# Down weights of experts 1 to 30: one 4 MB transfer in place of two of 2 MB

**Profile.** How to read it: one execution, slowest core, us unless ns; L and a number is a source line. 1 busy time by engine, 2 the same in 40 slices (tenths; PEclk the granted TensorE clock), 3 DMA queues, 4 the chain that set the end, 5 groups by cost and what they waited for, 6 DMA issues and landing times.

```text
span 1194.9 us, 14532 instructions
## 1 busy us (share of the span) xinstructions
PE 1144.9 (96%) x5679; PEld 543.8 (46%) x5679; DVE 404.1 (34%) x704; ACT 300.9 (25%) x484; POOL 37.7 (3%) x90
## 2 busy tenths in 40 slices
PE   7999999989999999999999999999989999999995
PEld 5889699863333333333333333333333333333332
DVE  5445684623222313232333222222222231313134
ACT  6752543432111111112111111111111111111113
POOL 2005300000000000000000000000000000000000
PEclk9999999989999999999999999999999999999999
DMA  9930435498999999999999999999999999999993
GB/s 358 339 158 1 196 142 210 190 390 357 423 428 428 429 429 427 428 428 430 428 428 428 429 428 430 428 426 429 428 430 429 428 426 429 428 430 428 427 425 142
DMA packets 35471, 445.01 MB, mean 372 GB/s; under 512 B 4116, under 2 KB 4692, under 8 KB 7664
## 3 DMA queue, kind: packets, MB, share of 16 engines
q1 hardware_dynamic: 25840, 319.56, 64.1%
q10 hardware_dynamic: 8496, 121.66, 23.9%
q0 software_dynamic: 1104, 3.35, 0.7%
HBM read 440.83 MB, written 3.73 MB: 372 GB/s over the span
## 4 chain that ended last, share of the span: by engine, by line
PE 94%; another core or an unknown queue 2%; DVE 2%; ACT 1%; DMA 1%; issue 0%; SPq 0%; DVEq 0%; ACTq 0%
PE ps L455 39%; PE ps L469 19%; PE ps L332 15%; PE ps L432 7%; PE ps L462 3%; PE ps L476 2%; PE ps L477 2%; PE ps L438 2%; PE ps L447 1%; ACT roundedA L323 1%; DMA regionB<-in_w_mk 1%; PE ps L1802 1%; PE ps L1814 1%; PE ps L444 1%; PE ps L1588 0%
## 5 line engine op out<-in xcount | busy, mean ns | idle before, releaser
L455 PE MATMUL ps<-regionB,regionP 128*64 128x512 f32 x1024 | 239.3, 611 | 12.9 <-DMA regionB<-in_w_up 12.9
L455 PE MATMUL ps<-regionA,regionP 128*64 128x512 f32 x1024 | 226.1, 598 | 7.6 <-DMA regionA<-in_w_up 6.8
L469 PE MATMUL ps<-regionD,regionP 128*64 128x512 f32 x992 | 225.0, 595 | 0.0
L753 DVE TENSOR_TENSOR regionP<-ps,regionP 128x512 f32<-128x512 f32 x32 | 22.1, 692 | 394.2 <-PE ps L438 394.2
L455 PEld LDWEIGHTS ps<-regionA,regionP 128*64 128x64 f32 x1024 | 72.1, 137 | 150.2 <-issue 138.0
L455 PEld LDWEIGHTS ps<-regionB,regionP 128*64 128x64 f32 x1024 | 69.4, 139 | 146.7 <-issue 130.7
L469 PEld LDWEIGHTS ps<-regionD,regionP 128*64 128x64 f32 x992 | 68.4, 137 | 129.0 <-issue 128.8
L747 DVE SCALAR_TENSOR_TENSOR roundedP<-regionP,roundedP 64x512 fp32r<-64x512 f32 x62 | 43.8, 746 | 158.4 <-ACT roundedP L629 158.4
L650 ACT ACTIVATE regionP<-ps 128x512 f32<-128x512 f32 x31 | 18.5, 597 | 288.2 <-PE ps L432 288.2
L432 PE MATMUL ps<-regionP 128*64 128x512 f32 x384 | 89.8, 603 | 1.2 <-DVE regionP L713 1.2
L783 DVE TENSOR_TENSOR regionP<-ps,regionP 128x1024 f32<-128x1024 f32 (+1 forms) x48 | 58.6, 1220 | 88.7 <-PE ps L477 85.1
(11 more groups left out here) (298 smaller groups left out, 1115.9 us busy)
## 6 DMA issues: line engine op xcount, KB each, us to landing
regionA<-in_w_up SPq DMA_DIRECT2D x64, 2048.0 KB, 43.5
regionB<-in_w_up SPq DMA_DIRECT2D x64, 2048.0 KB, 45.3
regionD<-in_w_down ACTq DMA_DIRECT2D x58, 2048.0 KB, 15.2
regionD<-in_w_down SPq DMA_DIRECT2D x4, 2048.0 KB, 19.1
regionD<-in_w_mv SPq DMA_DIRECT2D x4, 1024.0 KB, 20.7
regionD<-in_w_out SPq DMA_DIRECT2D x4, 1024.0 KB, 10.7
regionD<-in_w_mq SPq DMA_DIRECT2D x4, 1024.0 KB, 4.7
regionD<-in_w_mo SPq DMA_DIRECT2D x4, 1024.0 KB, 4.8
```

What stands on the lines that cost most here:

```text
L455: ins = pe.matmul(ps[64 * half:64 * half + 64, n_, :], XTe[:, k % 4, k // 4, :], w[:, k, 1024 * half + 512 * n_:1024 * half + 512 * n_ + 512],
L469: ins = pe.matmul(ps[64 * n_:64 * n_ + 64, at_bank, :], rows[:, k, :], w[:, k, 512 * n_:512 * n_ + 512], start=(k == 0), stop=(k == KT - 1))
```

**Old kernel.**

- time, median of 3: 1196.32 us
- span of the profiled execution (its page gives no time of its own beside it): 1194.9 us
- TensorE matmul busy: 1144.9 us (96%)
- VectorE / ScalarE busy: 404.1 us (34%) / 300.9 us (25%)
- moved by DMA: 445.01 MB, 372 GB/s over the span
- up chunk, 2 MB, median from issue to landing: 43.5 us (A), 45.3 us (B)
- down half, 2 MB, median from issue to landing: 15.2 us (ScalarE's queue), 19.1 us (SyncE's)

**Computes.**

```python
def expert_block(args):
    eid, tk, wt = args
    xb = t[tk]
    uu = xb @ w_up[eid] + b_up[eid]                     # w_up[e]: 1024 x 2048, 8 MB
    glu = jnp.minimum(uu[:, :D_FF], SWIGLU_LIMIT)
    lin = jnp.clip(uu[:, D_FF:], -SWIGLU_LIMIT, SWIGLU_LIMIT)
    act = glu * jax.nn.sigmoid(SWIGLU_ALPHA * glu) * (lin + 1.0)
    yb = act @ w_down[eid] + b_down[eid]                # w_down[e]: 1024 x 1024, 4 MB
    return yb * wt[:, None].astype(yb.dtype)
```

**Change tried.** The two halves become one transfer with a run of 32 KB for each partition, issued when both halves of the buffer have been multiplied. TensorE waits for the whole transfer before the first half of the product. Expert 30's transfer moves behind the last up chunk of expert 31 on SyncE's queue. Expert 0 still loads two halves, and expert 31 its three pieces. The same edit in the blocks for overflowing experts is left out here, and so is TensorE's there.

```diff
@@ moe_sync
-            def down_30(c_):
-
-                sp.wait_ge(S("down_done"), (E - 2) * 2 - 1 + c_)
-                sp.dma_start(wdn[:, 4 * c_:4 * c_ + 4, :], down_src(E - 2)[:, 4 * c_:4 * c_ + 4, :]
-                             ).then_inc(S(f"down_in{c_}"), 16)
+            def down_30():
+
+                sp.wait_ge(S("down_done"), (E - 2) * 2)
+                sp.dma_start(wdn, down_src(E - 2)).then_inc(S("down_in0"), 16)
 
             def one(e, h, pair, first, last):
                 if isinstance(e, int) and e + 2 >= E:
                     return
                 for c_ in range(4):
-                    if isinstance(e, int) and e == E - 3 and c_ == 3:
-                        down_30(0)
                     sp.wait_ge(S("up_done"), e * 4 + c_ + 1)
                     sp.dma_start((upA, upB)[h][:, 2 * c_:2 * c_ + 2, :], up_src(e + 2)[:, 2 * c_:2 * c_ + 2, :]
                                  ).then_inc(S(f"up{'AB'[h]}_in{c_}"), 16)
             over_experts(sp, one)
-            down_30(1)
+            down_30()
@@ moe_tensor
             def down(e, c_):
 
-                pe.wait_ge(S(f"down_in{c_}"), (e + 1) * 16)
+                if c_ == 0:
+                    pe.wait_ge(S("down_in0"), (e + 1) * 16)
+                elif isinstance(e, int) and e == 0:
+                    pe.wait_ge(S("down_in1"), 16)
                 down_product(pe, wdn, 4 * c_, 4).then_inc(S("down_done"), 1)
@@ moe_act
-                    def load_down(c_):
-                        act.dma_start(wdn[:, 4 * c_:4 * c_ + 4, :], down_src(e)[:, 4 * c_:4 * c_ + 4, :]
-                                      ).then_inc(S(f"down_in{c_}"), 16)
-                    behind = isinstance(e, int) and e >= E - 2
-                    if not behind:
-                        act.wait_ge(S("down_done"), e * 2 - 1)
-                        load_down(0)
                     act.wait_ge(S("down_done"), e * 2)
-                    if not behind:
-                        load_down(1)
+                    if not (isinstance(e, int) and e >= E - 2):
+                        act.dma_start(wdn, down_src(e)).then_inc(S("down_in0"), 16)
                     rows_read(e - 1, 1 - h, (e - 1) * 2)
```

More of the change, by code:

```diff
@@ L413, in moe_sync @@
                     sp.wait_ge(S("down_done"), (E + e * (NBLK - 1)) * 2)
-                    for c_ in range(2):
-                        sp.dma_start(wdn[:, 4 * c_:4 * c_ + 4, :], down_src(e)[:, 4 * c_:4 * c_ + 4, :]
-                                     ).then_inc(S(f"down_in{c_}"), 16)
+                    sp.dma_start(wdn, down_src(e)).then_inc(S("down_in0"), 16)
                 sp.wait_ge(S("up_done"), E * NBLK * 4)
@@ L600, in moe_tensor @@
                     for c_ in range(2):
-                        if b == 1:
-                            pe.wait_ge(S(f"down_in{c_}"), (E + e) * 16)
+                        if b == 1 and c_ == 0:
+                            pe.wait_ge(S("down_in0"), (E + e) * 16)
                         down_product(pe, wdn, 4 * c_, 4).then_inc(S("down_done"), 1)
```

**Predicted.** The prediction took the DMA engines to set the expert stage's pace. 3.9 us for the tail plus about 1 for slow matmuls, less 2 to 3 from the rate, gave about +2.5 us: 1198.8 us, between 1193.5 and 1203.5.

**After the run.** The edit hardly moved the run time (+0.34%).

The changed kernel takes 1199.61 us (median of 5, 1199.25 to 1201.56) against 1196.05 us: ratio 1.0034, 95% interval 1.0023 to 1.0044. The span of the profiled execution went from 1194.9 to 1197.5 us.

A forecast was written before the change was run, and what follows sets the result against it.

The forecast's parts named there:

- the tail: Expert 30's first down product: its 4 MB lands near 1164.2 us, so TensorE stalls 3.9 us with nothing hiding it.
- The term for slow matmuls: Behind expert 30's stall: 16 matmuls run slower, as after an earlier stall, costing about 1 us, up to 1.8.
- A later landing of the down weights is absorbed: Middle of the expert stage: waiting for whole down transfers costs nothing, since the transfers stay back to back.
- The gain in rate: Expert stage: 32 KB runs and 30 fewer transfers speed the loads, giving back 2 to 3 us, at most 7.

**Why the prediction was right, and where its terms were not.**

The forecast was 1198.8 us, slower as the likeliest outcome; 1199.61 us was measured.

**The main cause is the tail, and it is shown.** The prediction said that expert 30's down weights, loaded as one transfer behind expert 31's last up chunk, would land after TensorE is ready for them, with nothing left to hide the delay. In the changed kernel they land at 1162.6 us, and the first product on them starts at 1162.78 against 1160.32 us before: 2.46 of the 2.6 us by which the span grew. With this load alone changed the kernel took 1200.94 us, ratio 1.0035, as much as with the whole change (1.0034). With this load alone put back it took 1197.54 us, ratio 1.0012. The two losses add up to a little more than the whole, within their intervals: with this load alone changed, 1.7 us came from slow matmuls behind the stall (5.26 us for 16, against 3.58 before), which the changed kernel didn't have.

**It is the place in the queue.** With the 4 MB transfer kept but issued ahead of the last up chunk, the ratio is 1.0012 too. The transfer then landed 4 us before its product. It took only 12.2 us, in place of 17.8 in the changed kernel: the last up chunk was held back until it had been issued, and the DMA engines had run nearly dry ahead of it (161 GB/s from 1145 to 1150 us).

**The size of the tail was off.** 3.9 us of stall were forecast; the profile after shows a wait of 1.7 us, since the landing came 1.5 us earlier than the 1164.2 us assumed and TensorE reached the product some 0.7 us later; why the landing came earlier, no run shows. The term for slow matmuls, about 1 us, was nothing here: behind the stall 16 matmuls took 3.65 us, at a granted clock of 1.00. With the tail changed alone it was real: behind a stall of 2.4 us they took 5.26 us at a mean clock of 0.69, between the two levels of 1.2 and 2.4 GHz. The Trainium skill, page "TensorE: Matmul & The Clock Gate", section "What's actually happening", says that a TensorE that isn't kept busy is throttled; the clock of 0.69 after that stall agrees.

**"A later landing of the down weights is absorbed" held in the main and failed in part.** The prediction's reason was that the transfers stay back to back, so that the DMA engines go on setting the pace. At the start they did not stay so: from 300 to 360 us the rate was 415 in place of 429 GB/s, worth 2 us (60 x 14 / 429). Behind that it held, on a condition that the prediction left out: TensorE, with its waits, has to stay faster than the loads. Two experts took it 55.1 us before and 56.7 us after, with a wait of 1.0 to 1.5 us at every second transfer, and their 25.2 MB take 58.7 us at 429 GB/s. So it still caught up with the up weights, first waiting for them at 954 us in place of 692, and from there both kernels mostly go at the pace of the loads.

With the middle's loads changed and the tail as before, the kernel is still 0.12% slower (interval 0.03% to 0.21%, about 1.4 us), and what makes this up stays open. In all three profiles with merged loads in the middle, the way from the start of expert 28's down product to that of expert 29's took 26.7 to 27.1 us in place of 25.1: in the changed kernel expert 29's transfer was issued 7.7 us into that way (1117.98), where its first half had been issued 4.1 us into it before, and TensorE waits for the whole. Behind it no up weights keep TensorE waiting, so that is not given back. In two of the three a gain stands against it: the 16 matmuls behind the stall at about 1102 us took 3.65 us, where before they took 5.35. With that gain the execution profiled with the tail as before ended 0.6 us ahead of the old kernel's (1194.3 against 1194.9 us of span), rate loss at the start included (418 GB/s from 300 to 360 us). No run took these apart.

**The gain in rate was small and was spent.** 2 to 3 us were forecast. The steady rate did go from 429 to 430 GB/s (0.2%, some 2 us over 880 us), but the loss from 300 to 360 us is as large. So the sum came near partly by luck: 2.5 us for the tail and the slow matmuls in place of 4.9, and nothing given back in place of 2 to 3. What the longer runs went with was something else, which the prediction did not see: a larger share for the down queue. While a down load is in flight its queue moved 4.19 MB against 2.36 MB of up weights, where with equal runs it was 3.29 against 3.56 MB. The Trainium skill, page "DMA: Bandwidth & Descriptors", section "Queues, rings and completion order", says that a DMA engine takes turns between queues packet by packet; if a packet is one partition's run here, the estimate from that is 2 to 1. The profile does count packets of that size (128 for 4.19 MB), and the two shares above come near 2 to 1 and 1 to 1. A stretch of another run doesn't: with the merged load issued as two transfers with runs of 16 KB, the down queue had 57.7% from 674 to 690 us. Without the longer runs the later load is a bad trade: with those two transfers, both awaited, the kernel took 1225.64 us, 2.5% more than before. Two experts then took 58.8 us, as long as their bytes, so TensorE never caught up with the up weights. That the share makes the difference is argued, since the number of transfers changed along with it.

**What to carry to other kernels.**

Merging two transfers moves the first-needed bytes to the landing of the last ones: look for the place where nothing follows that can hide it, mostly the last few tiles, and there read the landing of the second half, not the first, against the start of the consumer. There the order of issue on one queue can matter more than the size of the transfer. Elsewhere, a wait of the engine costs little as long as the loads still set the pace: compare the engine's time for a round with its waits (here two experts) with that of the round's bytes. With two busy queues, run length may also change who gets the engines; try the longer runs on the queue whose buffer is single and whose round trip (load, use, load again) is the tightest.

**What the hardware showed that was not expected.**

- The queue with the longer runs got the larger share: 48% to 52% with 16 KB on both, 65% to 37% with 32 KB against 16 KB; the total stayed at 428 to 437 GB/s in these stretches. Run length isn't all: with two transfers of 16 KB runs in place of the merged one, the down queue had 49% to 58% in four stretches.
- A 4 MB load in runs of 32 KB landed in 18.5 to 18.9 us beside the up stream (600 to 1090 us). As two transfers with runs of 16 KB, issued at the same place, the second landed 17.3 to 23.1 us after its issue where TensorE waited for it (600 to 900 us), and the kernel took 26 us longer (1225.64 against 1199.61 us).
- Stalls of the same length did not always cost the clock. In the kernel before two stalls of 2.3 us ahead of the up product ended so (timeline: start us, us, engine and line, and the idle time before):

```profile
750.97 3.65 PE L455 MATMUL ps<-regionB,regionP 128*64 128x512 f32 x16 [2.32 <-DMA regionB<-in_w_up]
...
809.72 5.35 PE L455 MATMUL ps<-regionB,regionP 128*64 128x512 f32 x16 [2.33 <-DMA regionB<-in_w_up]
```

  The first 16 matmuls ran at full clock, the second 16 did not. In the changed kernel the many waits of 1.0 to 1.7 us were all followed by 3.65 us; its mean clock rose from 0.988 to 0.995, and TensorE's busy time fell from 1144.9 to 1139.9 us.
